# A decoder layer: attention caches in four smaller slots on GpSimd's queue, and a quarter of the last sums on VectorE

**Profiler page.** The page is one execution under the profiler, slowest core; times in us unless marked ns, Lnnn a source line. Parts: engine busy times, 40 slices in busy tenths (PEclk is TensorE's granted clock), DMA queues, the critical chain, the costliest instruction groups (busy, mean ns, idle before and its releaser), DMA issues.

```text
span 2748.3 us, 26248 instructions
## 1 busy us (share of the span) xinstructions
PE 2243.4 (82%) x9080; PEld 1320.2 (48%) x9080; DVE 1503.5 (55%) x2372; ACT 198.4 (7%) x375; POOL 913.8 (33%) x828
## 2 busy tenths in 40 slices
PE   8999999866779999796892767877777787777798
PEld 6666577641228888685781322333332333333243
DVE  7799820200006766767767566556666655666511
ACT  0111110300000100000201000000000000000000
POOL 0111100000002433433246454555554555555431
PEclk9999999989999999898996999999999899999999
DMA  5222377769997999999797999999999999999994
GB/s 203 100 102 100 114 305 272 288 257 420 388 380 305 395 422 422 422 422 369 303 375 303 422 422 422 422 422 422 422 422 422 415 421 419 422 422 422 422 390 167
DMA packets 133892, 959.29 MB, mean 349 GB/s; under 512 B 15936, under 2 KB 18752, under 8 KB 21184
## 3 DMA queue, kind: packets, MB, share of 16 engines
q0 software_dynamic: 92160, 671.13, 59.5%
q1 hardware_dynamic: 41664, 287.25, 26.4%
HBM read 950.42 MB, written 6.85 MB: 348 GB/s over the span
## 4 chain that ended last, share of the span: by engine, by line
DMA 47%; PE 24%; issue 12%; DVE 11%; POOL 6%; POOLq 0%; ACT 0%; SPq 0%; DVEq 0%; ACTq 0%
DMA arena<-in_peer_u,arena 32%; PE ps L600 7%; DMA arena<-in_peer_v,arena 6%; DMA arena<-in_w 5%; PE ps L572 5%; PE ps L998 5%; POOL arena L1378 4%; DMA arena<-in_cache_b 3%; PE ps L847 2%; PE ps L739 2%; DVE arena L1780 1%; POOL arena L1336 1%; DVE arena L1704 1%; DVE arena L1718 1%; PE ps L620 1%
## 5 line engine op out<-in xcount | busy, mean ns | idle before, releaser
L998 PE MATMUL ps<-arena 128*128 128x512 f32 x2048 | 948.2, 616 | 281.4 <-DVE arena L1794 276.0
L1780 DVE CUSTOM_DVE_ANT_0 arena<-arena 128x2048 f32<-128x2048 f32 x256 | 587.5, 2297 | 421.0 <-DMA arena<-in_peer_u,arena 419.4
L998 PEld LDWEIGHTS ps<-arena 128*128 128x128 f32 x2048 | 390.9, 197 | 838.6 <-issue 838.5
L572 PE MATMUL ps<-arena 128*128 128x256 f32 (+1 forms) x2944 | 675.4, 391 | 23.3 <-DVE arena L1742 21.1
L572 PEld LDWEIGHTS ps<-arena 128*128 128x128 f32 x2944 | 558.7, 191 | 130.6 <-issue 26.0
L1378 POOL DMA_INDIRECT arena<-in_peer_u,arena x256 | 326.9, 1277 | 503.4 <-DVE arena L1780 434.3
L1378 POOL DMA_INDIRECT arena<-in_peer_v,arena x256 | 298.1, 1164 | 143.2 <-issue 72.8
L1336 POOL DMA_INDIRECT arena<-in_peer_u,arena x64 | 97.9, 1530 | 442.7 <-DVE arena L1673 278.8
L600 PE MATMUL ps<-arena 128*128 128x320 f32 x768 | 216.4, 437 | 0.0
L847 PE MATMUL ps<-arena 128*64 128x512 f32 (+1 forms) x624 | 154.5, 624 | 50.9 <-DMA arena<-in_w 48.4
L1718 DVE SCALAR_TENSOR_TENSOR arena<-arena 128x2048 f32<-128x2048 f32 x63 | 148.1, 2351 | 76.4 <-DMA arena<-in_peer_v,arena 74.4
(11 more groups left out here) (246 smaller groups left out, 1185.8 us busy)
## 6 DMA issues: line engine op xcount, KB each, us to landing
arena<-in_w SPq DMA_DIRECT2D x204, 1024.0 KB, 7.8
arena<-in_cache_b SPq DMA_DIRECT2D x16, 2048.0 KB, 9.4
arena<-in_cache_a SPq DMA_DIRECT2D x16, 1280.0 KB, 8.4
arena<-in_peer_u,arena POOLq DMA_INDIRECT x320, 16.2
arena<-in_peer_v,arena POOLq DMA_INDIRECT x320, 17.4
out_kv<-arena SPq DMA_DIRECT2D x4, 960.0 KB, 11.3
arena<-in_xT SPq DMA_DIRECT2D x4, 640.0 KB, 7.9
arena<-in_ln SPq DMA_DIRECT2D x2, 1024.0 KB, 14.8
```

The costliest lines, as they stand in the source:

```text
L572: ins = pe.matmul(out, lhs(k), rhs(k), start=(k == 0), stop=(k == n - 1))
L998: ins = pe.matmul(ps[:, b0 + q, :], diag[:, e % DIAGS, :], vb[v][:, q * 512:(q + 1) * 512], start=False, stop=True, skip_group_check=True)
L1780: dve.tensor_tensor_reduce(ub[k], ub[k], htok[a], 1.0, 0.0, ALU.mult, ALU.add, act_[:, place, e:e + 1]).then_inc(u_used, 1)
```

**Old kernel.**

| | before |
|---|---|
| time, median of 3 runs | 2750.93 us (2746.36 to 2751.69) |
| profiled execution: time, span | 2750.1 us, 2748.3 us |
| TensorE busy | 2243.4 us (82%) |
| VectorE busy | 1503.5 us (55%) |
| GpSimd busy | 913.8 us (33%) |
| transfers | 959.29 MB, mean 349 GB/s |

**Reference program.**

```python
# attention over a cache, for each of three dilation groups
kg = jnp.take(k_pads[g], idx, axis=1)
vg = jnp.take(v_pads[g], idx, axis=1)
s = jnp.einsum('bqhd,bqkhd->bhqk', qg, kg) * scale
...
outs.append(jnp.einsum('bhqk,bqkhd->bqhd', p, vg))
...
# retrieval: gather a row of u per token and expert, dot it; gather a row of v, sum it weighted
ug = u_tab[eidx]
act = jax.nn.gelu(jnp.einsum('td,thkd->thk', xb, ug))
vg = v_tab[eidx]
out = jnp.einsum('thk,thkd->td', gate * act, vg)
```

**Patch.** The caches are cut into four parts of 4, 3, 3 and 3 blocks, each with a slot; the ring as a whole takes as many columns as the two slots did. GpSimd issues the cache loads, SyncE the weights alone. TensorE takes the parts at the same places in its order, four where it took two. In the last two heads TensorE multiplies 1536 of the 2048 columns; VectorE clears a tile of 128x512 in a slot of the rows of u once these are all used, and adds the last 512 columns of each row of v to it. A gather into a slot of v waits for both engines. At the end TensorE adds the tile to PSUM by one product with the identity.

```diff
-CPARTS = ((0, SPLIT), (SPLIT, CBLK))
+CPARTS = ((0, 4), (4, 7), (7, 10), (10, CBLK))
+CRING = len(CPARTS)
 CSTEPS = NB // 2
-CACHE_W = LANES * (CBLK - SPLIT) * P
+CACHE_W = LANES * 4 * P
...
-        cache = r.take(2, CACHE_W)
+        cache = r.take(CRING, CACHE_W)
...
+        quarter = ub[0][:, 0:512]
...
-            def caches(p, *ns):
-
-                for n in ns:
-                    k, part = n // 2, n % 2
-                    if p * SUBS + n >= 2:
-                        sp.wait_ge(cache_used, p * SUBS + n - 1)
-                    src = A["cache_b" if part else "cache_a"][(p * SUBS + n) // 2]
-                    sp.dma_start(cache[:, part, 0:src.shape[1]], src).then_inc(cache_in[part], 16)
-
-            def fill(x):
-
-                sp.wait_ge(used, N_SSM + x - RING + 1)
-                w(N_SSM + x)
-
-
-            caches(0, 0, 1)
-            fill(3)
-            fill(4)
...
-            fill(19)
+            for n in range(N_SSM + RING - 1, N_GLU + RING):
+                sp.wait_ge(used, n - RING + 1)
+                w(n)
...
-                b, part = (n // 2) % CSTEPS, n % 2
-                pe.wait_ge(cache_in[part], 16 * ((p * SUBS + n) // 2 + 1))
+                b, part = (n // CRING) % CSTEPS, n % CRING
+                pe.wait_ge(cache_in[part], 16 * ((p * SUBS + n) // CRING + 1))
...
-                keys(p, 0, 1)
+                keys(p, 0, 1, 2, 3)
                 between(p, 1)
                 probabilities_transposed(p, 0)
-                keys(p, 2)
+                keys(p, 4, 5)
                 attended(p, 0)
                 values_transposed(p, 1)
...
-                values(p, 0, 1)
+                values(p, 0, 1, 2, 3)
                 between(p, 8)
...
-                with pe.Fori(0, PH) as h:
+                def head(h, first, blocks):
                     for e in range(PTOP):
-                        n = a * EXPERTS + e
+                        n = first + e
                         v = e % VRING
                         pe.wait_ge(vsem[v], h * (16 * PTOP // VRING) + (16 * (n // VRING + 1) + (16 * EA // VA if v < VA else 0)))
                         pe.wait_ge(dg_ready, h * PTOP + (n + 2))
                         hold(pe)
-                        for q in range(4):
+                        for q in range(blocks):
                             ins = pe.matmul(ps[:, b0 + q, :], diag[:, e % DIAGS, :], vb[v][:, q * 512:(q + 1) * 512],
                                             start=False, stop=True, skip_group_check=True)
                         ins.then_inc(v_used2, 1)
+
+                if a == 0:
+                    with pe.Fori(0, PH) as h:
+                        head(h, 0, 4)
+                else:
+                    with pe.Fori(0, PH - LAG) as h:
+                        head(h, EXPERTS, 4)
+                    with pe.Fori(0, LAG) as h:
+                        head(h, EXPERTS + (PH - LAG) * PTOP, 3)
+                    pe.wait_ge(quarter_used, VRING + LAG * PTOP)
+                    pe.matmul(ps[:, b0 + 3, :], ident, quarter, start=False, stop=True,
+                              skip_group_check=True).then_inc(quarter_done, 1)
...
+            def caches(p, lo, hi):
+
+                for n in range(lo, hi):
+                    m, k = p * SUBS + n, n % CRING
+                    if m >= CRING:
+                        pool.wait_ge(cache_used, m - CRING + 1)
+                    src = A[f"cache_{k}"][m // CRING]
+                    pool.dma_start(cache[:, k, 0:src.shape[1]], src).then_inc(cache_in[k], 16)
+
             pool.wait_ge(fin_done, STILES + 2)
+            caches(0, 0, CRING)
             pool.wait_ge(qz_zero, 1)
             for p in range(PAIRS):
                 for hh in range(2):
@@ -1325,10 +1307,14 @@
                         pool.wait_ge(cache_used, p * SUBS)
                     ins = spread_sample(hh, *(qkv[:, j * PER_HEAD + g, SEQ:T] for g in range(NG)))
                 ins.then_inc(qz_ready, 1)
+                caches(p, CRING, SUBS // 2 + CRING)
                 pool.wait_ge(pt_ready, 5 * p + 5)
                 for hh in range(2):
                     ins = spread_sample(hh, *(ptc[:, g, hh * SAMPLE:(hh + 1) * SAMPLE] for g in range(NG)))
                 ins.then_inc(qz_ready, 1)
+                caches(p, SUBS // 2 + CRING, SUBS)
+                if p + 1 < PAIRS:
+                    caches(p + 1, 0, CRING)
...
-            def gather(table, half, e, bufs_, used_, sems, h):
+            def gather(table, half, e, bufs_, used_, sems, h, last=None):
 
                 pool.wait_ge(used_, h * PTOP + (e + 1))
+                if last is not None:
+                    pool.wait_ge(quarter_used, last * PTOP + (e + 1))
...
-                rows(None, h + (HEADS - LAG))
+                rows(None, h + (HEADS - LAG), h)
...
+            dve.wait_ge(u_used, URING + HEADS * PTOP)
+            dve.memset(quarter, 0.0).then_inc(quarter_used, VRING)
             with chain.loop(LAG, 2) as g:
+                dve.wait_ge(quarter_used, g * PTOP + VRING)
                 weights(g + (HEADS - LAG))
                 for e in range(PTOP):
+                    n = EXPERTS + (PH - LAG) * PTOP + e
+                    v = e % VRING
                     diagonal(1, g + (HEADS - LAG), e)
+                    dve.wait_ge(vsem[v], g * (16 * PTOP // VRING) + (16 * (n // VRING + 1) + (16 * EA // VA if v < VA else 0)))
+                    dve.wait_ge(quarter_used, g * PTOP + (VRING + e))
+                    STT(quarter, vb[v][:, 3 * 512:], wgt[:, e:e + 1], quarter, ALU.mult,
+                        ALU.add).then_inc(quarter_used, 1)
+            dve.wait_ge(quarter_done, 1)
             second_norm(1)
```

More of the change, by code:

```diff
@@ L374, in layer_kernel @@
         att_in = sem("attention_constants")
-        cache_in = [sem(f"cache_in_{k}") for k in range(2)]
+        cache_in = [sem(f"cache_in_{k}") for k in range(CRING)]
         cache_used = sem("cache_used")
@@ L406, in layer_kernel @@
         gelu_ready, dg_ready = sem("expert_gelu"), sem("diagonals")
-        seeded = sem("alpha_h_seeded")
+        quarter_used, quarter_done = sem("quarter_rows_used"), sem("quarter_added")
         l2_in, l2_sq, y_ready, y_out = sem("ln2_in"), sem("ln2_sqrt"), sem("y_ready"), sem("y_out")
@@ L814, in _ @@
                 between(p, 2)
-                keys(p, 3, 4)
+                keys(p, 6, 7, 8, 9)
                 between(p, 3)
                 probabilities_transposed(p, 1)
-                keys(p, 5)
+                keys(p, 10, 11)
                 attended(p, 1)
-                keys(p, 6)
+                keys(p, 12, 13)
                 between(p, 4)
-                keys(p, 7)
+                keys(p, 14, 15)
                 between(p, 5)
@@ L828, in _ @@
                 pe.wait_ge(qz_ready, 2 * p + 2)
-                values(p, 0, 1)
+                values(p, 0, 1, 2, 3)
                 between(p, 8)
-                values(p, 2, 3)
+                values(p, 4, 5, 6, 7)
                 between(p, 9)
-                values(p, 4, 5)
+                values(p, 8, 9, 10, 11)
                 between(p, 10)
-                values(p, 6, 7)
+                values(p, 12, 13, 14, 15)
                 between(p, 11)
@@ L1378, in gather, with rows @@
                 pool.indirect_dma_start(bufs_[s], None, A[table], off).then_inc(sems[s], 16)
-            def rows(u, v):
+            def rows(u, v, last=None):
                 if u is not None:
@@ L1390, in rows @@
                     if v is not None:
-                        gather("peer_v", vh, e, vb, v_used2, vsem, v)
+                        gather("peer_v", vh, e, vb, v_used2, vsem, v, last)
             for h in range(LAG):
@@ L1943, in lay_out @@
     both = both.reshape(2, PAIRS, 2, 2, CSTEPS, P, CBLK, P).transpose(1, 0, 4, 5, 2, 3, 6, 7)
-    for name, (c0, c1) in zip(("cache_a", "cache_b"), CPARTS):
-        out[name] = both[..., c0:c1, :].reshape(PAIRS * 2 * CSTEPS, P, LANES * (c1 - c0) * P)
+    for k, (c0, c1) in enumerate(CPARTS):
+        out[f"cache_{k}"] = both[..., c0:c1, :].reshape(PAIRS * 2 * CSTEPS, P, LANES * (c1 - c0) * P)
     out["ln1"] = np.stack([x["ln1_g"].reshape(KT, P).T, x["ln1_b"].reshape(KT, P).T], axis=1)
```

**Effect.** New time over old: 0.9881, so faster.

The kernel after the change takes 2714.68 us (median of 4 runs, 2712.9 to 2717.69) against 2748.64 us (2740.88 to 2751.69) for the kernel before in the same comparison: ratio 0.9881, 95% interval 0.9863 to 0.9899.

What follows compares the result with a forecast made beforehand. The prediction took cache loads (idle, then lower clock) to bound the attention's cache products and TensorE's product width the tail; 2750.9 - 18 (attention) - 23 (tail) = 2710 us, range 2697 to 2726.

Steps and rivals of the forecast that it cites:

- The tail: Last two heads, 33 experts from 2621.96 us: 3.44 us each falls to 2.58, net gain 23 us.
- hide: Tail: VectorE's quarter sum, about 0.6 us beside a 0.28 us diagonal, costs no time of its own.
- The late start of the gathers: Tail: gathers start near 2622.5 us instead of 2607.69; TensorE, done at 2625.4, waits until about 2628.
- that lower clock: Attention: after idle, 64 cache products take 3.64 us instead of 1.96, costing about 8 us more.
- two closing products: End of the tail: two closing products on TensorE cost 0.9 us.
- The attention: About 340 to 604 us: of 33 us of idle and lower clock, 18 us counted as gained.
- The step that failed: Attention: slots stood empty at 250 GB/s while SyncE's queue waited behind weights; GpSimd's own queue would refill sooner.
- the other: Attention: four smaller slots hold the same thirteen blocks but refill sooner.
- the last value steps: End of attention: last four, 13.6 MB, 32 us at 422 GB/s beside some 21 us of TensorE work, stay transfer-bound.
- The sum of the forecast: Whole kernel: 18 us from the attention and 23 us from the tail, off 2750.9 us.
- The rival: Attention: GpSimd's loads land in 16 us instead of 9, adding about 60 us, near 2788 us; chance of slower 0.05.

Runs made afterwards that it cites:

- the quarter sum alone: The kernel before with only the change's part in the last two heads, caches as before: 2726.86 us, ratio 0.9926.

**Why the prediction was right in its time and not in every step.**

The time was forecast at 2710 us, 2697 to 2726, and measured at 2714.68 us. The main cause of the gain is TensorE's smaller share of the products in the last two heads. From the end of the last dot to the end of the execution the kernel took 126.8 us before and 105.3 us after. With everything of the change kept, waits and VectorE's sum too, but TensorE at full width again, it took 132.0 us. With this part of the change alone the kernel took 2726.86 us against 2747.11.

**The tail, forecast 23 us, measured 21.5 us: right in its mechanism, one term short.** TensorE was taken to set the pace at 3.44 us an expert, and at 2.58 us with three quarters; with no gap at the start it took 82.6 us for 32. VectorE was forecast to hide at 0.6 us a sum; it took 0.75 us, and it hid: VectorE waited another 53.8 us in all for the 32 gathers. One sum started 2.5 us after the other, as the forecast's 2.49 us for one expert's rows has it. The late start of the gathers was priced at about 3 us, and cost 5.1, measured by clearing the tile earlier in other columns: TensorE idled 3.24 us, and then its first records stood 0.86 us apart instead of 0.43, at a granted clock of 0.52. The prediction had counted that lower clock in the attention and left it out here. The Trainium skill, "TensorE: Matmul & The Clock Gate", section "What's actually happening", has the clock at half rate when cold and full when busy; the two spacings and the two granted clocks agree. The "two closing products" are one product that shows as two records; its cost, forecast 0.9 us, was 0.87.

**The attention, forecast 18 us, measured 9.25 us: mis-sized by half, and one of its two reasons was wrong.** The step that failed says that slots stood empty "while SyncE's queue waited in order behind weights"; the other, that smaller slots refill sooner, held. With the two old slots and their loads on GpSimd's queue, away from the weights, the first product behind the attention came at 608.11 us, against 605.32 before. With the four smaller slots and their loads still on SyncE's queue in the old order it came at 592.56, against 596.07 in the change as made. The smaller slots are the cause of all of the gain; over all executions they bring the second pair of heads from 109.2 to 114.1 us down to 100.3 to 103.7, on either queue. All variants hold thirteen blocks. The likely reason, not tried apart, is that a slot of three or four blocks is free for its next load after fewer products, and its products start when fewer blocks have landed. From 540 to 580 us the transfers moved 250 GB/s before and 254 with two slots on GpSimd's queue, but 300 in the change and 307 with four slots on SyncE's queue. The Trainium skill, "DMA: Bandwidth & Descriptors", section "Issuing engines are not separate DMA queues", says that transfers started by SyncE or GpSimd run on the same 16 DMA engines and that a second issuer saves only time on its sequencer; that the queue alone gave nothing here agrees.

What made the size come out at half: TensorE still idled 15.1 us before cache products, of 25.0, and the slow products behind such waits stayed, 56.9 us busy against 58.3. The forecast had 33 us in both, the 25.0 of idle and 8 of slow products, and gave back 18 of them. It had rightly said that the last value steps stay bound by transfers, but put these at 422 GB/s. From 550 to 555 us nothing moved at all, while TensorE was at other work: GpSimd's next loads waited for cache products to free their slots until 556.80 us. From there to the last cache products at 587.80 us, three steps of values, the transfers moved 357 GB/s. So the waits of the last three steps remained, one of 4.85 us and seven shorter ones, 11.4 us together, and behind several of them the clock was low: from 580 to 592 us the granted clock was 0.57, and groups of 24 products took 1.51 us there and 0.86 us elsewhere.

A loss of about 2 us in the first pair of heads was not foreseen at all: with the four slots on GpSimd's queue TensorE idled 1.2 to 2.3 us there, and with them on SyncE's queue not at all. The change's second pair still started 1 us earlier than before, so this took away part of a gain. GpSimd's first four cache loads share the transfers with the constants of the first softmax. The last of these, 3 KB, landed after 10.4 us instead of 3.6, and VectorE waited 5.55 us for it. The Trainium skill, "DMA: Bandwidth & Descriptors", section "Queues, rings and completion order", has each DMA engine take turns between the queues it has work for; a small load that slows beside another queue's 3.4 MB, and does not when it stands ahead of them on one queue, agrees with it.

**Of the missing 9 us of the attention, 4 were made up by chance.** The two profiled executions differ by another 4.2 us in a stretch behind the first dot of the loop over heads, 123.2 against 119.0 us. No part of the change acts there. Kernels with the change's work up to that place took 119.0 to 124.9 us for it, and one with the code of before took 118.1. The smaller slots with their loads on GpSimd's queue, without the quarter sum, took 2738.96 us against 2747.11, and the quarter sum alone 20 us less than before, 28 us together, where the whole change measured 34. The sum of the forecast, 41 us, was above all of these. Without the 4.2 us the kernel would have taken about 2719 us, an estimate from these marks: still in the range, but further from the 2710.

**The rival, a load issued by GpSimd that takes 16 us to land, did not come.** These loads landed in 8.6 us (768 KB) and 6.6 us (1 MB), medians, and GpSimd needed 0.53 us to issue one.

**What to carry to other kernels.**

When a stream waits for its buffers, first try the same bytes cut into more, smaller slots. Which queue issues the loads is a second question, to be tried by itself, since a large load on a new queue can delay small ones that used to go first. Where one engine sets the pace of a tail and another idles, moving a share of the width can pay in full, as here, where the pace went from 3.44 to 2.58 us an expert. The transfers need 2.49 us an expert (an estimate from 1.05 MB at 422 GB/s), so a larger share would gain little more; that was not tried. But what the helper needs, such as a cleared tile, has to be ready before the tail starts.

**What was not expected of the hardware.**

TensorE had paused 1.3 us in every 5 us at the full clock, and behind one gap of 3.24 us its next weight loads stood 0.86 us apart and not 0.43, at a granted clock of 0.52. With all of the change but TensorE at full width the same came behind a gap of 3.25 us, at a granted clock of 0.50. The cache loads issued by GpSimd were no slower than SyncE's: 8.6 us to landing for 768 KB on either queue, the median of 48.
